# Reordered cross-attention and paired-head prompt attention in a two-layer model step

**Profiler page.** How to read it: one execution, slowest core, us unless ns; L and a number is a source line. 1 busy time by engine, 2 the same in 40 slices (tenths; PEclk the granted TensorE clock), 3 DMA queues, 4 the chain that set the end, 5 groups by cost and what they waited for, 6 DMA issues and landing times. The chain is left out here.

```text
span 2865.1 us, 44500 instructions
## 1 busy us (share of the span) xinstructions
PE 2407.4 (84%) x17933; PEld 1825.3 (64%) x17933; DVE 1859.1 (65%) x2095; ACT 957.8 (33%) x1346; POOL 178.6 (6%) x268
## 2 busy tenths in 40 slices
PE   6966889679897899997989868883899999999982
PEld 5765656339676788885767747673456565656561
DVE  5456778873644654446566765435689989898973
ACT  2102123001120100002222221202688888888860
POOL 1131000121100000000000000002000000000001
PEclk9977889765998999998999979996899999999995
DMA  4555223344553222123232212434699999999963
GB/s 167 147 162 203 96 99 114 93 117 119 192 219 147 89 101 97 62 89 119 93 118 93 104 52 107 159 148 148 258 384 381 390 378 392 380 390 379 386 246 92
DMA packets 156880, 537.70 MB, mean 188 GB/s; under 512 B 15787, under 2 KB 51543, under 8 KB 149057
## 3 DMA queue, kind: packets, MB, share of 16 engines
q1 hardware_dynamic: 122018, 439.46, 40.7%
q0 software_dynamic: 18528, 85.75, 8.8%
q10 hardware_dynamic: 16128, 9.64, 1.2%
HBM read 501.55 MB, written 45.80 MB: 191 GB/s over the span
## 5 line engine op out<-in xcount | busy, mean ns | idle before, releaser
L767 PE MATMUL vector_unit<-arena,weight_parts 128*128 128x260 bf16 (+1 forms) x3888 | 446.3, 278 | 29.1 <-DVEq L2675 11.9
L767 PEld LDWEIGHTS vector_unit<-arena,weight_parts 128*128 128x128 f16 (+1 forms) x3888 | 384.0, 99 | 87.2 <-DVEq L2675 12.6
L1362 PE MATMUL vector_unit<-weight_parts,arena 128*128 128x512 bf16 (+3 forms) x1536 | 318.7, 364 | 3.7 <-PE scalar_unit L1324 3.0
L767 PE MATMUL scalar_unit<-arena,weight_parts 128*128 128x260 bf16 (+3 forms) x2160 | 248.9, 277 | 12.7 <-DVE arena L1951 12.4
L1362 PEld LDWEIGHTS vector_unit<-weight_parts,arena 128*128 128x128 f16 (+1 forms) x1536 | 148.2, 98 | 150.6 <-issue 7.8
L767 PEld LDWEIGHTS scalar_unit<-arena,weight_parts 128*128 128x128 f16 (+2 forms) x2160 | 212.5, 99 | 45.6 <-issue 8.1
L2787 DVE SCALAR_TENSOR_TENSOR weight_parts<-stream_ring,weight_parts 128x2048 f16<-128x2048 f32 (+2 forms) x108 | 204.8, 1940 | 21.6 <-ACT weight_parts L1795 21.3
L2787 DVE SCALAR_TENSOR_TENSOR weight_parts<-arena,weight_parts 128x2048 f16<-128x2048 f32 (+2 forms) x106 | 196.5, 1896 | 26.8 <-ACT weight_parts L1795 26.8
L1178 PE MATMUL scalar_unit<-arena,weight_parts 128*128 128x260 bf16 (+1 forms) x1536 | 180.9, 280 | 8.2 <-ACT arena L1703 6.0
L1885 DVE TENSOR_TENSOR weight_parts<-stream_ring,weight_parts 128x4096 bf16<-128x4096 f32 (+3 forms) x45 | 184.2, 4094 | 1.5
L1178 PEld LDWEIGHTS scalar_unit<-arena,weight_parts 128*128 128x128 f16 (+1 forms) x1536 | 153.2, 100 | 34.6 <-ACT arena L1703 6.3
(11 more groups left out here) (486 smaller groups left out, 3434.7 us busy)
## 6 DMA issues: line engine op xcount, KB each, us to landing
stream_ring<-in_expert_w_gu SPq DMA_DIRECT2D x80, 1024.0 KB, 9.3
arena<-in_expert_w_gu SPq DMA_DIRECT2D x80, 1024.0 KB, 9.2
arena<-in_expert_w_dn SPq DMA_DIRECT2D x64, 704.0 KB, 8.1
stream_ring<-in_expert_w_dn SPq DMA_DIRECT2D x64, 704.0 KB, 7.6
stream_ring<-in_mem_kv SPq DMA_DIRECT2D x16, 2048.0 KB, 8.7
stream_ring<-in_ffn_w_gu SPq DMA_DIRECT2D x11, 2048.0 KB, 7.7
stream_ring<-in_xattn_wkv SPq DMA_DIRECT2D x8, 2048.0 KB, 8.1
stream_ring<-in_w_in_odd SPq DMA_DIRECT2D x8, 2048.0 KB, 7.9
```

The source lines that it names most:

```text
L767: ins = mm(u[0:cols, a * 512:a * 512 + w], weight if i else weight.bitcast(F16), x.bitcast(F16) if j else x, start=(k == 0 and i + j == 0) ...
L1362: ins = mm(bank, stay if x else stay.bitcast(F16), move.bitcast(F16) if w else move, start=(k == 0 and x + w == 0), stop=(k == kc - 1 and ...
```

**Old kernel.**

| | before |
|---|---|
| median of three runs | 2871.4 us |
| the profiled execution, its time and its span | 2866.77 us, 2865.1 us |
| TensorE busy, VectorE busy, ScalarE busy | 84%, 65%, 33% |
| mean granted TensorE clock | 0.906 |
| prompt attention: first and last start of the value product (L924) | 284.9 us, 519.3 us |
| cross-attention of layer 0: start of the value turns (L1068) to the output projection (L767) | 820.5 to 898.1 us |
| cross-attention of layer 1: the same | 1813.6 to 1891.4 us |

**Computes.**

```python
def cross_attn(h, kv, wq, wo):
    q = (h @ wq).reshape(B, T, X_HEADS, X_HD) * (X_HD ** -0.5)
    s = jnp.einsum('bqhd,bmhd->bhqm', q, kv[:, :, 0].astype(q.dtype)).astype(jnp.float32)
    p = jax.nn.softmax(s, axis=-1).astype(q.dtype)
    o = jnp.einsum('bhqm,bmhd->bqhd', p, kv[:, :, 1].astype(q.dtype)).reshape(B, T, X_HEADS * X_HD)
    return o @ wo
...
        xp = xp + cross_attn(rms_norm(xp, norm_xattn[l]), mkv, xattn_wq[l], xattn_wo[l])
        xs = xs + cross_attn(rms_norm(xs, norm_xattn[l]), cache_mem_kv[l], xattn_wq[l], xattn_wo[l])
```

**Modification.** A step of the prompt attention is now head `g` of both key groups instead of two heads of one group. The two score products contract over partitions 0 to 63 and 64 to 127, the two value products write output rows 0 to 63 and 64 to 127 with 64 weight columns each, and the bias table is stored interleaved to match. In cross-attention the turn of the memory values goes between two chunks of the query projection, the samples' keys come first, prompt blocks and sample products are interleaved anew, and the copy of the scores from PSUM to SBUF is gone: VectorE takes the maximum and ScalarE the exponential straight from PSUM, and the PSUM unit is released after the exponential.

```diff
     def step(i):
-        return i // 8, i // 4 % 2, i // 2 % 2, i % 2
+        return i // 8, i // 2 % 4, i % 2
...
-            load(E[:, h, :], toep_dram[h, 127:127 + P * 640].rearrange("(p n) -> p n", p=P)[:, 0:S], "toep_back")
+            load(E[:, h % 4 * 2 + h // 4, :], toep_dram[h, 127:127 + P * 640].rearrange("(p n) -> p n", p=P)[:, 0:S], "toep_back")
...
         def scores(i):
-            for g in range(2):
-                ins = mm(u[:, g * 512:g * 512 + (qb + 1) * P], Q[64 * k:64 * k + 64, 2 * gp + g, qb * P:(qb + 1) * P],
+            for k in range(2):
+                ins = mm(u[:, k * 512:k * 512 + (qb + 1) * P], Q[64 * k:64 * k + 64, g, qb * P:(qb + 1) * P],
                          KV[64 * k:64 * k + 64, 2 + 2 * br, 0:(qb + 1) * P], start=True, stop=True)
...
             if br == 0:
-                mm(o[:, 0:256], VC[0:wc, :], CPT[0:wc, h:h + 2, :].rearrange("p a b -> p (a b)"), start=True, stop=False)
+                for k in range(2):
+                    mm(o[64 * k:64 * k + 64, 0:P], VC[0:wc, 64 * k:64 * k + 64], CPT[0:wc, 4 * k + g, :], start=True, stop=False)
             for kb in range(qb + 1):
-                ins = mm(o[:, 0:256], VTOK[:, br, kb, :], PTS[i % 2][:, kb, :, :].rearrange("p a b -> p (a b)"),
-                         start=(br == 1 and kb == 0), stop=(kb == qb))
+                for k in range(2):
+                    ins = mm(o[64 * k:64 * k + 64, 0:P], VTOK[:, br, kb, 64 * k:64 * k + 64], PTS[i % 2][:, kb, k, :],
+                             start=(br == 1 and kb == 0), stop=(kb == qb))
...
         def cross(l):      # TensorE
-            project(H, DC, DC, 4, ["scalar"] * DC, wait_chunks="normed")
+            project(H, DC, DC, 4, ["scalar"] * DC, wait_chunks="normed", after=turn_memory)
...
-            scores(0)
-            scores(1)
             pe.wait_ge(sem("qxp_ready"), due("qxp_ready"))
             sample_scores(0)
             sample_scores(1)
+            score_units.append(due("vector_unit_free", 0) % UNITS)
+            scores(0)
+            scores(1)
+            sample_scores(2)
             turn_probs(0)
+            sample_scores(3)
             values(0)
             scores(2)
-            sample_scores(2)
-            sample_scores(3)
             turn_probs(1)
-            values(1)
-            scores(3)
             pe.wait_ge(sem("xs_probs"), due("xs_probs"))
             for t in range(2):
                 ins = nc.tensor.transpose(keys[:, t * P:(t + 1) * P], XS[:, t * P:(t + 1) * P], ident[:, :])
             ins.then_inc(sem("samples_turned"), 1)
-            turn_probs(2)
-            values(2)
+            values(1)
+            scores(3)
             pe.wait_ge(sem("xs_T"), due("xs_T"))
             sample_values(0)
+            turn_probs(2)
             sample_values(1)
+            values(2)
             turn_probs(3)
             sample_values(2)
             sample_values(3)
...
             def exp_scores(qb):      # ScalarE
+                u = psum_v[(score_units[l] + (qb > 0)) % UNITS]
                 for h in range(4):
-                    ins = A(XP[:, qb % 2, h, :], XP[:, qb % 2, h, :], ACT.Exp, bias=small[:, m + h:m + h + 1], accum_out=small[:, m + 4 + h:m + 5 + h])
+                    ins = A(XP[:, qb % 2, h, :], u[:, h * MEM:(h + 1) * MEM], ACT.Exp, bias=small[:, m + h:m + h + 1], accum_out=small[:, m + 4 + h:m + 5 + h])
...
         def shift_scores(i):      # VectorE, prompt attention
-            V.tensor_tensor(SC[:, i % 3, :, 0:w], s3, E[:, h:h + 2, off:off + w], ALU.add).then_inc(sem("vector_unit_free"), 1)
+            V.tensor_tensor(SC[:, i % 3, :, 0:w], s3, E[:, 2 * g:2 * g + 2, off:off + w], ALU.add).then_inc(sem("vector_unit_free"), 1)
...
-            dst = CA[64 * k:64 * k + 64, 2 * gp:2 * gp + 2, qb * P:(qb + 1) * P]
-            got = u[64 * k:64 * k + 64, 0:256].rearrange("p (a b) -> p a b", a=2)
+            dst, got = CA[:, g, qb * P:(qb + 1) * P], u[:, 0:P]
...
-            def shift_scores(qb):      # VectorE, cross-attention
+            def max_scores(qb):
                 u = next_unit()
-                V.tensor_copy(XP[:, qb % 2].rearrange("p a b -> p (a b)"), u[:, :]).then_inc(sem("vector_unit_free"), 1)
-                V.tensor_reduce(small[:, m:m + 4], XP[:, qb % 2], AX, ALU.max, negate=True).then_inc(sem("xmax"), 1)
+                V.tensor_reduce(small[:, m:m + 4], u[:, :].rearrange("p (a b) -> p a b", a=4), AX, ALU.max, negate=True).then_inc(sem("xmax"), 1)
...
             def scale_probs(qb):
                 dve.wait_ge(sem("xexp"), due("xexp"))
+                dve.sem_inc(sem("vector_unit_free"), 1)
...
-            shift_scores(0)
-            shift_scores(1)
+            max_scores(0)
+            max_scores(1)
             scale_probs(0)
-            read_values(0)
-            shift_scores(2)
             scale_probs(1)
             samples_used(sampled[8 * l + 3])
             V.tensor_reduce(small[:, 104:105], keys[:, 0:MEM], AX, ALU.max, negate=True).then_inc(sem("sample_shifted"), 1)
-            read_values(1)
+            V.memset(XST[:, :, :, :, :], 0.0).then_inc(sem("vector_steps"), 1)
...
-            V.memset(XST[:, :, :, :, :], 0.0).then_inc(sem("vector_steps"), 1)
-            shift_scores(3)
+            read_values(0)
+            max_scores(2)
...
             scale_probs(2)
+            read_values(1)
+            max_scores(3)
+            scale_probs(3)
             read_values(2)
-            scale_probs(3)
```

More of the change, by code:

```diff
@@ L466, in rows_after @@
         return (b + 1, c - 3) if kind == "gu" and c in (3, 4) and b + 1 < BLOCKS else None
-    conv_units, key_units = [], []
+    conv_units, key_units, score_units = [], [], []
     def other(unit):
@@ L847, in compressed_scores @@
             u = take_unit["vector"]()
-            for k in range(2):
-                for g in range(4):
+            for g in range(4):
+                for k in range(2):
                     ins = mm(u[:, 512 * k + g * 16:512 * k + g * 16 + wc], Q[64 * k:64 * k + 64, g, qb * P:(qb + 1) * P],
@@ L863, in scores @@
         def scores(i):
-            qb, k, gp, br = step(i)
+            qb, g, br = step(i)
             pe.wait_ge(sem("vector_unit_free"), due("vector_unit_free"))
             u = take_unit["vector"]()
-            for g in range(2):
-                ins = mm(u[:, g * 512:g * 512 + (qb + 1) * P], Q[64 * k:64 * k + 64, 2 * gp + g, qb * P:(qb + 1) * P],
+            for k in range(2):
+                ins = mm(u[:, k * 512:k * 512 + (qb + 1) * P], Q[64 * k:64 * k + 64, g, qb * P:(qb + 1) * P],
                          KV[64 * k:64 * k + 64, 2 + 2 * br, 0:(qb + 1) * P], start=True, stop=True)
@@ L919, in _ @@
             pe.wait_ge(sem("probs_T"), due("probs_T"))
-            h = 4 * k + 2 * gp
             if br == 0:
-                mm(o[:, 0:256], VC[0:wc, :], CPT[0:wc, h:h + 2, :].rearrange("p a b -> p (a b)"), start=True, stop=False)
+                for k in range(2):
+                    mm(o[64 * k:64 * k + 64, 0:P], VC[0:wc, 64 * k:64 * k + 64], CPT[0:wc, 4 * k + g, :], start=True, stop=False)
             for kb in range(qb + 1):
-                ins = mm(o[:, 0:256], VTOK[:, br, kb, :], PTS[i % 2][:, kb, :, :].rearrange("p a b -> p (a b)"),
-                         start=(br == 1 and kb == 0), stop=(kb == qb))
+                for k in range(2):
+                    ins = mm(o[64 * k:64 * k + 64, 0:P], VTOK[:, br, kb, 64 * k:64 * k + 64], PTS[i % 2][:, kb, k, :],
+                             start=(br == 1 and kb == 0), stop=(kb == qb))
             ins.then_inc(sem("vector_unit_ready"), 1)
@@ L1060, in cross, with turn_memory @@
         def cross(l):
-            project(H, DC, DC, 4, ["scalar"] * DC, wait_chunks="normed")
-            pe.wait_ge(sem("mem_in"), 16 * (l + 1))
-            for t in range(2):
+            def turn_memory(chunk):
+                if chunk not in (4, 5):
+                    return
+                t = chunk - 4
+                pe.wait_ge(sem("mem_in"), 16 * (l + 1))
                 pe.wait_ge(sem("scalar_unit_free"), due("scalar_unit_free"))
@@ L1069, in cross @@
                 ins.then_inc(sem("scalar_unit_ready"), 1)
-            pe.wait_ge(sem("mv_ready"), due("mv_ready"))
+            project(H, DC, DC, 4, ["scalar"] * DC, wait_chunks="normed", after=turn_memory)
             def scores(qb):
@@ L1623, in cross @@
                 act.wait_ge(sem("scalar_unit_free"), sent("scalar_unit_free"))
-            act.sem_inc(sem("qx_ready"), 1)
[L1625 to L1630, removed]
+                if c in (4, 5):
+                    act.wait_ge(sem("scalar_unit_ready"), due("scalar_unit_ready"))
+                    u = next_unit()
+                    A(MV[:, c - 4, :], u[:, :], ACT.Copy).then_inc(sem("scalar_unit_free"), 1)
+                    act.wait_ge(sem("scalar_unit_free"), sent("scalar_unit_free"))
+            act.sem_inc(sem("qx_ready"), 1)
             def exp_scores(qb):
@@ L1654, in cross @@
             read_probs()
```

(34 more changed lines are left out.)

**Effect.** Run time went down by 1.5%.

The changed kernel takes 2825.8 us (median of four runs, 2820.3 to 2830.4) against 2869.1 us for the kernel before (2866.3 to 2872.4). The ratio is 0.9849, with a 95% interval of 0.9829 to 0.9869: 43 us less.

The account below looks back on a forecast made before the run. It took TensorE to bound most prompt-attention steps and the last sample value items to end cross-attention; 2871.4 us less 20 us and 30 us gave 2821 us, between 2800 and 2845 us 8 times in 10.

Parts of the forecast that it names:

- the last items of sample values end the stage: Cross-attention: the last two sample value items end the stage; layer 1's stage of 78 us ends 16 us earlier.
- its size of 30 us: Cross-attention: 32 us less for both layers' stages together, of which 30 us were counted.
- a copy of 1.2 us out of each block's chain: Cross-attention: a 1.2 us copy in each block's chain goes, counted within the 30 us.
- The strongest slower way: Both attentions: unpaired small products add some 15 us, PSUM units held through the exponential 20 us: 2880 us; slower, chance 0.03.
- pairs of products on disjoint column halves overlap: Prompt attention, value products: column groups overlap as a trace of before shows; 13 us taken from the values.
- row halves do too: Prompt attention, score products: row halves overlap, though no row shows it; 15 us taken from the scores.
- The term of 20 us: Prompt attention: 20 us counted, as VectorE is nearly full and can give at most its 46 us of waiting.
- the expert stage should only start earlier: Expert stage: both changed stretches lie before it, so it should only start earlier; no gain of its own counted.

**Why the prediction held, and where it was off.**

The forecast of 2821 us, in a range of 2800 to 2845 us, was a sum of 30 us less for cross-attention and 20 us less for the prompt attention; 2825.8 us was measured. The main cause of the outcome is the new order in cross-attention: with that part of the change alone the kernel took 2839.8 us against 2869.2 us, 29.4 of the 43 us, and with the new order alone, the copy of the scores kept, 2843.2 us.

**Cross-attention, the mechanism.** It was said that the last items of sample values end the stage, since an item is asked for only when the slot of the one two before it is free, and that the samples' keys first would bring them forward. In layer 1 the last item was asked for 57.7 us into the stage before and 38.7 us after, and TensorE was done with it 70.2 us and 53.2 us in. The stages went from 76.3 and 76.6 us to 60.4 and 60.0 us, 32.5 us together, of which the value turns, about 2 us a layer, only moved into the query projection. The step was right, and so was its size of 30 us (29.4 us with this part alone). In layer 1 TensorE's waits for the last items fell only from 5.80 to 4.53 us; the items were used earlier because work had been put into other waits, the longest of them 6.10 us for a softmax. The products behind that wait had run at a granted clock of 0.52 and taken 3.8 us more than at full clock. The prediction doesn't name this gain, and it counted the copy too high, so the good size is in part luck.

**Cross-attention, the copy.** The sum also counted a copy of 1.2 us out of each block's chain. That step was wrong in the main: with the copy put back, and only the order new, the stages took 60.2 and 60.1 us, against 58.1 and 60.5 us without the copy, so in layer 1 it was no longer on the path that set the end, and layer 0 was 2.1 us longer with it, at a clock of 0.97 against 1.00. TensorE had other blocks' and samples' products to do while a softmax ran. What the copy's absence is worth in the whole kernel is some 3.4 us between two medians whose intervals overlap, where four copies of 1.2 us a layer would be about 10 us.

**PSUM units held longer.** The strongest slower way had TensorE stall on units held through the exponential. It didn't: its only waits of over 1 us in layer 1's stage were 1.12 and 1.14 us for VectorE near the start and 4.53 us for the last item, ahead of the 3.1 us before the output projection that was there before too.

**Prompt attention, the overlap.** It was said that pairs of products on disjoint column halves overlap, as a row of before showed on column strips, and it was taken without a row that row halves do too. Both hold. The Trainium skill's page "TensorEngine Tiling (Array Packing)", section "Key Properties", says that different tiles can load weights and multiply in parallel; this case agrees, with two score products of 512 columns in 1.13 us after against 1.98 us before, and eight value products of 128 columns in 1.09 us in turns against 1.58 us one key group after the other.

**Prompt attention, the size.** The term of 20 us was too large. TensorE's busy time over the stretch fell from 222.0 to 189.2 us, yet the stretch shortened by 15.8 us (266.0 to 250.2 us), and the kernel by 13.9 us on top of the new cross-attention and by 7.7 us without it. The first reason is VectorE. Its wait for the value products, 46.0 us before, was where the gain was to come from, and only 12.2 us of it went. In the second of the four query blocks, where VectorE also normalises memory chunks, the stretch went from 64.4 to 63.9 us although TensorE's busy time fell by 6.5 us; TensorE waited for VectorE instead. In the last block three of VectorE's steps of 6.47 us follow one another without a wait. Without the row maximum, 26 us of VectorE's work, the stretch was 13.8 us shorter again, 7.9 us of it in the third block, where the clock also rose from 0.94 to 1.00. The Trainium skill's page "TensorEngine Tiling (Array Packing)", section "PSUM Bottleneck", warns that after a fourfold speed-up of TensorE the PSUM copy may become the bottleneck; here, at under twofold, it is VectorE's work as a whole, of which reading PSUM is a part.

The second reason is probably the clock, which no run held fixed. It shows in the kernel with the scores issued twice and the values one group after the other, which gives up both overlaps: TensorE had more to do, the first query block took 52.3 us at a clock of 1.00 instead of 55.5 us at 0.91, and the stretch was 214.5 us instead of 218.1 us long. In the last query block, where the clock was 1.00 with and without them, the block went from 49.2 to 41.5 us with this part of the change, and to 46.5 us without the overlaps: 5.0 of the 7.7 us are theirs.

**What was left untouched.** It was said that the expert stage should only start earlier, and nothing there contradicts it: from the end of the second cross-attention to the end of the span the kernel took 974.4 us before and 969.7 us after. The sum also put nothing for the other untouched stretches. For the attention part alone that failed. From the attention's end to the end of the second cross-attention the kernel took 1383.9 us instead of 1371.1 us at the same instruction count, and its unchanged cross-attentions 81.0 and 79.9 us instead of 76.3 and 76.6 us at a clock of 0.87 instead of 0.91. The two parts of the change therefore don't add up: 7.7 and 29.4 us alone, 43 us together. The other four variants of the attention part that kept the old cross-attention had the two stages at 76.4 to 79.7 us, and all five took 1376.5 to 1389.1 us from the attention's end to there, so a loss appears in every one; before has a single profiled execution to set beside them. That an earlier start is what leads to the lower clock isn't shown.

**What to carry to other kernels.**

Where a ring of few slots feeds a stage, the moment when an item is used up is the moment when a later one is asked for: put the uses early and spread them, and let the compute that depends on nothing streamed fill the gaps. Then look again at what was counted on the old chain, as the copy here, since it may have left the path. A wait of TensorE can cost more than its length, since the products behind it may run at the lower clock: look at the clock behind the longest waits too. When two engines are both nearly full, halving the work of one gives only the distance to the other; read the second engine's steps for waits before sizing the gain, and compare variants in a stretch where the granted clock is the same.

**What the runs showed of the hardware that was not expected.**

With more work on TensorE a stretch was shorter, in one profiled execution each: with the scores issued twice the prompt attention took 213.3 us instead of 218.1 us, and with the values unpaired as well 214.5 us. The granted clock was higher with it, over the third block from 0.94 (57.5 us long) to 1.00 (54.8 us with the scores twice, and 53.8 us at 0.99 with only the values unpaired). In after, the last block had 0.96 in one execution and took 43.0 us, where the same code in the kernel with the attention part alone took 41.5 us at 1.00. No run separates the clock from the work that was added.

A wait cost more than its length. Before the change TensorE was idle for 6.10 us in layer 1's cross-attention, and over the next 9.8 us the granted clock was 0.52, near the lower level of 1.2 GHz: 32 records that took 3.84 us elsewhere in the stage took 6.74 us. After the change it was idle for 4.53 us before the last item, and the 32 records behind took 3.64 us, at 0.50, where others like them took 1.93 us.

Float32 products of 64 by 128 weights and 512 columns on the two row halves took 1.13 us as a pair, 57% of the 1.98 us that two on one half took, and the pairs went on overlapping between products of other shapes and turns.
